# An encoder layer on eight cores: GpSimd multiplies the first three head pairs' attention sums by their reciprocal denominators

### Which function is being tuned?

```python
proj = einsum('bsd,de->bse', x, w_in)             # q, k, v, fourier input, two gates
for g, (window, dilation) in enumerate(((128, 1), (512, 4), (2048, 16))):
    o, lse = dilated_window_attention(q_g, k_g, v_g, bias_g, window, dilation)   # 8 heads of 64
attn   = sum_g softmax_g(lse) * o_g               # = sum_g (P_g V_g) / sum_g (row sums of P_g)
y_attn = attn @ w_attn_out                        # 512 -> 1024
y_four = real(fft2(u_f)) @ w_fourier_out
mix    = (sigmoid(ga) * y_attn + sigmoid(gf) * y_four) @ w_out
h      = layer_norm(ALPHA * x + mix)
out    = layer_norm(ALPHA * h + relu(h @ w_up + b_up)**2 @ w_down + b_down)
```

### What does the change do?

The products of pairs 0, 1 and 2 leave VectorE's steps and are issued by GpSimd, eight in a row, at blocks 3, 6 and 9, behind the load of the weights of block k + 2. Those who waited for them (the next sums in the same accumulator, the third and fourth broadcast, a DFT load, TensorE and ScalarE in later stages) wait for GpSimd's semaphore `p_attn`. The products of pair 3 stay on VectorE. Two weight casts lose the wait for a product that stood ahead of them.

```diff
-PRODUCTS_AT = {(10, 2): ((2, 0), (2, 1)), (10, 3): ((2, 2), (2, 3)), (11, 0): ((2, 4),), (11, 1): ((2, 5),),
-               (11, 2): ((2, 6),), (11, 3): ((2, 7),)}
-for _pp in range(2):
-    for _n in range(6):
-        PRODUCTS_AT[3 * _pp + 4, 2 + _n] = ((_pp, _n),)
-    for _n in range(2):
-        PRODUCTS_AT[3 * _pp + 5, _n] = ((_pp, 6 + _n),)
...
             if t == 0 and first and pp >= 2:
-                dve.wait_ge(d_attn.sem, d_attn.at((s, pp - 2, 7)))
+                dve.wait_ge(p_attn.sem, p_attn.at((s, pp - 2, 7)))
...
                 if (k, i) in RECIP_AT:
                     reciprocals(s, RECIP_AT[k, i])
-                for sums in PRODUCTS_AT.get((k, i), ()):
-                    product(s, *sums)
...
+        def product(s, pp, n):
+
+            e2, q = n // 4, n // 2
+            cs = cs512(n % 4)
+            if n % 2 == 0:
+                pool.wait_ge(rden_in[q % 2].sem, rden_in[q % 2].at((s, pp, q)))
+            if n == 0:
+                pool.wait_ge(d_acc.sem, d_acc.at((s, 3 * pp + 2, last_tile(3 * pp + 2))))
+            pool.tensor_tensor(out=attnT[64 * e2:64 * e2 + 64, pp, cs], in0=acc[pp % 2][0:64, e2, cs],
+                               in1=rbc[s][q % 2][:, 512 * (n % 2):512 * (n % 2) + 512],
+                               op=ALU.mult).then_inc(p_attn.sem, p_attn.tick((s, pp, n)))
...
             for k in range(12):
                 for _ in range((0, 1, 2, 2)[k] if k < 4 else 1 if k in (6, 9) else 0):
-                    if k in (6, 9):
-                        pool.wait_ge(d_attn.sem, d_attn.at((s, k // 3 - 2, 5)))
                     cast_weight()
                 if k == 0:
                     load_wv(s, 2)
                 if k + 2 < 12:
                     load_wqk(s, k + 2)
+                if k in (3, 6, 9):
+                    for n in range(8):
+                        product(s, k // 3 - 1, n)
...
                 if q >= 2 and pp < 3:
-                    sp.wait_ge(d_attn.sem, d_attn.at((s, pp, 2 * q - 3)))
+                    sp.wait_ge(p_attn.sem, p_attn.at((s, pp, 2 * q - 3)))
...
-            sp.wait_ge(d_attn.sem, d_attn.at((s, 2, 7)))
+            sp.wait_ge(p_attn.sem, p_attn.at((s, 2, 7)))
             load_dft(s, 3)
```

More of the change, by code:

```diff
@@ L286, in emit @@
                         "d_y", "d_z", "d_st", "d_h", "d_relu", "d_res", "d_o"))
-    p_pow, p_ah, p_o = ev("p_pow"), ev("p_ah"), ev("p_o")
+    p_pow, p_ah, p_o, p_attn = ev("p_pow"), ev("p_ah"), ev("p_o"), ev("p_attn")
     place = {}
@@ L496, in merge @@
             pe.wait_ge(wfo_in.sem, wfo_in.at(s))
+            pe.wait_ge(p_attn.sem, p_attn.at((s, 2, 7)))
             pe.wait_ge(d_attn.sem, d_attn.at((s, 3, 7)))
@@ L738, in fourier @@
                 bk = bank[place[s, "p", kt, 2]]
+                if kt == 0:
+                    act.wait_ge(p_attn.sem, p_attn.at((s, 2, 7)))
                 act.wait_ge(f_mm.sem, f_mm.at((s, "p", kt, 2)))
@@ L906, in reciprocals, with product @@
             dve.reciprocal(out=rd, in_=rd).then_inc(d_rec.sem, d_rec.tick((s, pp)))
-        def product(s, pp, n):
+        def product(s, n):
             e2, q = n // 4, n // 2
             cs = cs512(n % 4)
-            b = q if pp == 3 else q % 2
             if n % 2 == 0:
-                dve.wait_ge(rden_in[b].sem, rden_in[b].at((s, pp, q)))
+                dve.wait_ge(rden_in[q].sem, rden_in[q].at((s, 3, q)))
             if n == 0:
[L916 to L919, removed]
+                dve.wait_ge(d_acc.sem, d_acc.at((s, 11, last_tile(11))))
+            dve.tensor_tensor(out=attnT[64 * e2:64 * e2 + 64, 3, cs], in0=acc[1][0:64, e2, cs],
+                              in1=rbc[s][q][:, 512 * (n % 2):512 * (n % 2) + 512],
+                              op=ALU.mult).then_inc(d_attn.sem, d_attn.tick((s, 3, n)))
         def muls(s, n):
@@ L990, in fourier @@
             for n in range(8):
-                product(s, 3, n)
+                product(s, n)
         def merge(s):
@@ L1307, in rdenominators @@
                 if q >= 2 and pp < 3:
-                    sp.wait_ge(d_attn.sem, d_attn.at((s, pp, 2 * q - 3)))
+                    sp.wait_ge(p_attn.sem, p_attn.at((s, pp, 2 * q - 3)))
                 elif q < 2 and pp > 0:
-                    sp.wait_ge(d_attn.sem, d_attn.at((s, pp - 1, 2 * q + 5)))
+                    sp.wait_ge(p_attn.sem, p_attn.at((s, pp - 1, 2 * q + 5)))
                 sp.dma_start(out=rbc[s][b], in_=rden_s[:, q * H:(q + 1) * H].to_broadcast([64, H])).then_inc(
```

### What did one profiled run look like?

The page is one execution under the profiler, slowest core; times in us unless marked ns, Lnnn a source line. Parts: engine busy times, 40 slices in busy tenths (PEclk is TensorE's granted clock), DMA queues, the critical chain, the costliest instruction groups (busy, mean ns, idle before and its releaser), DMA issues.

```text
span 2217.5 us, 32960 instructions; the slowest of 8 cores (2197.8 to 2217.5 us)
## 1 busy us (share of the span) xinstructions
PE 2110.2 (95%) x11282; PEld 1029.4 (46%) x11282; DVE 1051.4 (47%) x1825; ACT 725.7 (33%) x1276; POOL 338.4 (15%) x299
## 2 busy tenths in 40 slices
PE   6999998799999999998999999988999999999997
PEld 3455555344444444443444655543444444444443
DVE  1225777344545545354242267764345454554533
ACT  2445654122332222312124455532223223222220
POOL 2000000000033214041120000000003050321402
PEclk9999999899999999999999999998999999999999
DMA  9755335644563452626731012155113527345341
GB/s 141 147 67 78 57 61 143 163 86 76 88 247 112 153 189 109 244 77 203 188 102 33 11 39 46 35 135 152 29 20 133 190 76 255 107 161 182 114 171 75
DMA packets 54563, 260.47 MB, mean 117 GB/s; under 512 B 8602, under 2 KB 8754, under 8 KB 34620
## 3 DMA queue, kind: packets, MB, share of 16 engines
q1 hardware_dynamic: 36052, 197.28, 25.3%
q0 software_dynamic: 18352, 61.09, 18.0%
HBM read 299.98 MB, written 38.28 MB: 153 GB/s over the span
## 4 chain that ended last, share of the span: by engine, by line
PE 85%; DMA 6%; DVE 4%; issue 2%; POOL 1%; ACT 1%; SPq 0%; DVEq 0%; POOLq 0%; ACTq 0%
PE bank L564 18%; PE bank L559 16%; PE bank L355 15%; PE bank L505 10%; PE bank L343 7%; PE bank L516 5%; PE bank L532 5%; DMA wup<-wup_s 3%; PE bank L439 3%; PE bank L415 2%; DMA xs<-x 1%; PE bank L469 1%; DMA rbc<-rden_s 1%; PE bank L545 1%; DVE st L1013 1%
## 5 line engine op out<-in xcount | busy, mean ns | idle before, releaser
L559 PE MATMUL bank<-h1T,wup 128*128 128x512 bf16 x2048 | 450.4, 382 | 24.2 <-DMA wup<-wup_s 16.6
L564 PE MATMUL bank<-wdn,hidT 128*128 128x512 bf16 x2048 | 448.4, 379 | 0.9 <-ACT xT L640 0.9
L355 PE MATMUL bank<-xT,wqk 128*128 128x512 bf16 x1536 | 355.9, 380 | 0.4
L559 PEld LDWEIGHTS bank<-h1T,wup 128*128 128x128 bf16 x2048 | 200.1, 98 | 273.1 <-issue 38.1
L1084 DVE TENSOR_SCALAR rr<-bank,pvec 128x512 f32<-128x512 f32 x256 | 190.9, 750 | 252.3 <-PE bank L559 251.3
L564 PEld LDWEIGHTS bank<-wdn,hidT 128*128 128x128 bf16 x2048 | 200.0, 98 | 235.7 <-issue 1.1
L796 ACT ACTIVATE hidT<-rr 128x512 bf16<-128x512 f32 x256 | 161.1, 629 | 292.1 <-DVE rr L1084 291.8
L505 PE MATMUL bank<-xT,wg 128*128 128x512 bf16 x1024 | 236.3, 385 | 16.2 <-DVE attnT L917 16.2
L355 PEld LDWEIGHTS bank<-xT,wqk 128*128 128x128 bf16 x1536 | 141.4, 98 | 174.0 <-issue 16.6
L885 DVE TENSOR_TENSOR acc<-bank,acc 65x512 f32<-65x512 f32 (+2 forms) x154 | 128.7, 869 | 129.9 <-PE bank L439 129.4
L1001 DVE TENSOR_TENSOR t<-bank,gts 128x512 f32<-128x512 f32 x128 | 88.2, 691 | 196.5 <-PE bank L516 196.4
(11 more groups left out here) (96 smaller groups left out, 1693.4 us busy)
## 6 DMA issues: line engine op xcount, KB each, us to landing
wup<-wup_s SPq DMA_DIRECT2D x64, 1024.0 KB, 6.1
wdn<-wdn_s SPq DMA_DIRECT2D x64, 1024.0 KB, 6.9
row<-x SPq DMA_DIRECT2D x32, 512.0 KB, 7.7
out<-row SPq DMA_DIRECT2D x32, 512.0 KB, 2.7
wqk<-wqk POOLq DMA_DIRECT2D x24, 512.0 KB, 6.6
xs<-x POOLq DMA_DIRECT2D x32, 256.0 KB, 9.4
wup_s<-wup POOLq DMA_DIRECT2D x8, 1024.0 KB, 16.0
rbc<-rden_s SPq DMA_DIRECT2D x32, 256.0 KB, 5.1
```

The costliest lines, as they stand in the source:

```text
L355: ins = pe.matmul(bk[:, :], wqk[:, k % 2, which, dc, :], xT[s][:, dc, cs512(tq)], start=dc == 0, stop=dc == 7)
L559: ins = pe.matmul(bk[:, :], wup[:, n % 2, dc, j * 128:(j + 1) * 128], h1T[:, dc, :], start=dc == 0, stop=dc == 7)
L564: return pe.matmul(bk[:, :], hidT[:, fc, sub * 128:(sub + 1) * 128], wdn[s][(8 * tq + 4 * half + fc // 8) % 5][:, fc % 8, :], start=fc == ...
```

### How fast was the old version?

| what | value |
|---|---|
| time, median of 3 runs | 2217.62 us |
| the profiled execution | 2219.05 us, slowest core's span 2217.5 us |
| PE busy in the span | 2110.2 us (95%) |
| DVE busy | 1051.4 us (47%) |
| ACT busy | 725.7 us (33%) |
| POOL busy | 338.4 us (15%) |
| one product on DVE (L917), median | 678 ns, x64 |
| wqk load, issue to landing, median | 6.6 us (512 KB, x24) |
| rbc load, issue to landing, median | 5.1 us (256 KB, x32) |

### Did it help?

About level: a run takes 0.42% more time than it did.

| | before | after |
|---|---|---|
| median of 8 runs | 2218.35 us | 2229.91 us |
| profiled execution, slowest core's span | 2217.5 us | 2229.2 us |

The ratio of after to before is 1.0042, with a 95% interval of 1.0028 to 1.0056: the kernel is slower by about 9 us. (Some executions of both kernels ran with one die at a lower clock; the ratio leaves them out.)

A forecast was written before the change was run, and what follows sets the result against it. The prediction took TensorE to bound the attention stage. From 2217.6 us it took off 8 us for the last stretch and added 26 us for four stalls and the lower clock: 2236 us, range 2214 to 2254.

The forecast's parts named there:

- Most of the products free nothing: Attention stage: TensorE's slices are 96 to 100% busy, so most of the 48 products moved, 0.68 us each, free nothing critical.
- The last blocks give back 8 us in all: Last attention stretch, where products, folds and sums share VectorE: about 4 us per sequence comes back, 8 us in all.
- Four stalls of 5 us, 20 us: Pairs 0 and 1, both sequences: projection weights, loaded behind eight GpSimd products, come late; TensorE stalls about 5 us each, 20 us.
- 1.5 us for each stall by a lower clock: After each of the 4 stalls TensorE's clock is lower, some 1.5 us each, bringing the 20 us to 26 us.
- The way to the other side: Products near 1.2 us, broadcasts in 3.5 us: weights a microsecond or so late, last stretch's gain wins, 2212 us.

### Why was the prediction right, and where its sizes were off?

The prediction said 2236 us, slower within 2%; the kernel took 2229.91 us, ratio 1.0042 (1.0028 to 1.0056). Its loss and its gain are both there, at the places it named, but it forecast +18 us and +9 us were measured.

**The main cause.** GpSimd works in program order, and the change puts eight products ahead of the load of the projection weights of blocks 6 and 9, in each of the two sequences. On core 1, the slowest of the profile, the first of these loads is issued at 230.83 us instead of 212.15 us, and TensorE waits for such weights four times, 16.3 us in all; three of these waits are followed by matmuls at half clock. With all 48 products on GpSimd and only those loads issued ahead of them the kernel took 2211.33 us (ratio 0.997, 0.996 to 0.9981), and no core waited for the weights. With all products on VectorE as before and only the loads made late it took 2239.89 us (1.0099, 1.0082 to 1.0116). So the late load is both needed and enough for the loss.

**"Most of the products free nothing": right.** With only the 16 products of pair 2 moved the kernel took 2213.51 us (0.9974, 0.9962 to 0.9986); with all 48 moved and the loads first it was no faster beyond the noise. In blocks 3 to 8 TensorE sets the pace (in the kernel before it is busy for 118.5 of the 120 us from 210 us on, core 1), and 32 products less on VectorE bring nothing.

**"The last blocks give back 8 us in all": right.** From the reciprocal of pair 2 to that of pair 3 the cores gain 3.3 us in the first sequence and 3.7 us in the second (medians over the cores), 7.0 us. TensorE's waits for VectorE's sums fall from 10.0 us to 3.6 us on core 1.

**"Four stalls of 5 us, 20 us": the mechanism right, the size about twice too high.** The waits are four, before the projections that read the weights of blocks 6 and 9, but they add up to between 7.1 and 16.3 us, by core, with a median of 9.7 us. The forecast was a chain: the broadcasts of the denominators, 5.1 us each, the eight products, 1.4 us each, then 0.7 + 6 us for the weights. Counted from the reciprocal, in which VectorE inverts the pair's denominators, it had the load issued after 20.6 us and the weights needed after 22.1 us. Medians over the cores for the four loads:

| | forecast | measured |
|---|---|---|
| issue of the load, behind the reciprocal | 20.6 us | 18.5, 18.5, 18.4, 19.2 us |
| from there to the first matmul with the weights | 6.7 us | 5.7, 6.1, 5.5, 5.5 us |
| TensorE ready for it, behind the reciprocal | 22.1 us | 22.3, 22.1, 21.4, 21.6 us |
| wait | 5 us | 2.1, 2.5, 2.6, 3.1 us |

The broadcasts were the term behind the first row. For pairs 0 and 1 the first of the four lands after 3.7 us and the third, which reuses its buffer, after 3.5 us (medians), and not 5.1. The first one had taken 5.0 us or more in the kernel before, where the weight load shares its time, and takes 3.6 to 3.7 us again with the products on VectorE and only the load late. The third took 3.4 to 3.5 us before as well, so the median over all 32 broadcasts was the wrong figure for it. The products cost what was said, 1.41 us each in pairs 0 and 1 (over all 48, 1.58 us on core 1). The way to the other side that the prediction named had the broadcasts nearly right, at 3.5 us, and the products, at 1.2 us, too fast. On core 4, where the load is issued 17.6 us behind the reciprocal, the first stall is 0.54 us:

```profile
207.81 0.35 DVE L902 RECIPROCAL rd<-rd 128x32 f32<-128x32 f32 x1
...
209.69 10.02 SPq L1317 DMA_DIRECT2D rbc<-rden_s  x4
213.80 5.40 POOL L1150 TENSOR_TENSOR attnT<-acc,rbc 64x512 bf16<-64x512 f32 x4 [25.27 <-DMA rbc<-rden_s]
220.07 5.40 POOL L1150 TENSOR_TENSOR attnT<-acc,rbc 64x512 bf16<-64x512 f32 x4 [0.87 <-DMA rbc<-rden_s]
225.43 0.77 POOL L1134 DMA_DIRECT2D wqk<-wqk  x1
...
230.83 1.89 PE L348 MATMUL bank<-xT,wqk 128*128 128x512 bf16 x8 [0.54 <-DMA wqk<-wqk]
```

On core 1 the weights took 7.9 us from the issue to the first matmul, against 5.4 us here; why the cores differ so is open.

**"1.5 us for each stall by a lower clock": near on the median, and in part by luck.** In the four stretches with a stall, each from the reciprocal of pair 0 or 1 to that of the next pair, a core loses 15.0 us in the median and waits 9.7 us for the weights. The remaining 5.3 us, 1.3 us for each stall, are slower matmuls: TensorE's busy time there grows by 5.1 us in the median. But the ground for the term was thin: it came from two stretches of 20 us in the kernel before, and the one with 4.4 us of idle time has a clock of 0.83, while the one with 6.0 us has 1.00. The price is uneven, too. On core 1 a wait of 4.38 us was followed by eight matmuls of 3.25 us in all instead of 1.89, and one of 2.24 us by no fall of the clock; on core 0 a wait of 1.97 us was followed by this (windows of 2 us, with the busy times of PE, PEld, DVE, ACT and POOL, the granted clock, the DMA share and GB/s):

```profile
230.00:232.00 2.00, 0.04 (x2) 0.02 (x1) 1.58 (x3) 1.11 (x3) 1.02 (x2) 1.00 0.97 140
232.00:234.00 2.00, 1.99 (x7) 0.82 (x8) 0.00 (x0) 0.00 (x0) 0.00 (x0) 0.67 1.10 199
234.00:236.00 2.00, 2.00 (x17) 1.29 (x15) 0.19 (x1) 0.60 (x1) 0.00 (x0) 0.50 1.49 310
```

So the length of the wait alone does not settle what the clock does. The Trainium skill, page "TensorE: Matmul & The Clock Gate", section "Part 1: The HAM clock gate", lists two states of the clock, 1.2 GHz when idle and 2.4 GHz when busy; the windows here agree, with a granted clock of 0.50 or 1.00 and mixtures where a change falls inside.

**In sum,** 15.3 us lost in the four stretches (their medians added) instead of 26, and 7.0 us gained instead of 8: +8.3 us instead of +18. The term that was mis-sized is how late the weights come, and with it the four stalls: 9.7 us instead of 20. A load that is late by a few us against a deadline magnifies every error in the terms before it, since 1 us less in the chain takes 1 us from each of four stalls.

### What carries over to other kernels?

Before work is moved to an engine that also issues loads, list what stands behind it in that engine's program and when each load is first needed; here a block's time of 21 us was all the slack there was, and eight products with their waits for broadcasts used up 18 to 19 us of it, so that a load of 5.5 to 6 us came late. Wait-free or early loads go ahead of work that must wait for data: the same 48 products cost 9 us or, with the loads ahead of them, gained 7 us. And only the products in the stretch where VectorE paced TensorE were worth moving.

### What did the runs show of the hardware?

GpSimd's products slowed VectorE down, and that was not in the prediction. This is the timeline of VectorE on core 0 in the kernel that has all 48 products on GpSimd and the weight loads ahead of them; products run on GpSimd from 219.02 to 224.28 us:

```profile
218.16 0.83 DVE L932 TENSOR_TENSOR PT<-PT,tab 128x448 bf16<-128x448 bf16 x2
219.91 0.86 DVE L881 TENSOR_TENSOR acc<-bank,acc 65x384 f32<-65x384 f32 x1 [0.92 <-PE bank L432]
220.77 2.38 DVE L932 TENSOR_TENSOR PT<-PT,tab 128x448 bf16<-128x448 bf16 x2
```

The same stretch in the kernel before, on core 1:

```profile
218.41 0.83 DVE L937 TENSOR_TENSOR PT<-PT,tab 128x448 bf16<-128x448 bf16 x2
220.15 0.85 DVE L885 TENSOR_TENSOR acc<-bank,acc 65x384 f32<-65x384 f32 x1 [0.92 <-PE bank L439]
221.01 0.83 DVE L937 TENSOR_TENSOR PT<-PT,tab 128x448 bf16<-128x448 bf16 x2
```

Two bias multiplications, which read both inputs from SBUF, take 2.38 us instead of 0.83 us beside the products. In the change as timed their mean over the run rises from 404 to 476 ns; with only the 16 products of pair 2 on GpSimd it is 418 ns. The sums `acc<-bank,acc`, which read one input from PSUM, keep their time. This holds one by one: over the 8 cores of the kernel after, 331 multiplications ran beside a product for most of their time and took 965 ns in the mean, where the same ones took 395 ns before; for 201 sums it is 894 against 890 ns, and for 55 copies out of PSUM 489 against 488 ns. The Trainium skill, page "SBUF — State Buffer", section "Who interferes with whom", states this: a VectorE instruction with two SBUF inputs contends with a GpSimd instruction that reads SBUF, and one with at most one SBUF input, outside the two-port modes, does not. These rows agree in both halves.

So 22 of the 32.6 us that the products took on VectorE came back as slower multiplications. It cost no time here: with all 48 products moved and the loads first, where the multiplications take 475 ns, the kernel took 2211.33 us, and with 16 moved 2213.51 us. TensorE waited 0.2 us in all for such a multiplication in the first of these two (core 0). Where VectorE is the bottleneck, the same move would give back about 11 of the 33 us, an estimate from these sums that no run here tests.
